# Two transformer blocks on one core: mean squares of the new residual as wide products in four column groups, inverse roots spread by transposes

## The chip, the core and the metric

The kernel runs on one core of one Trainium2 chip. The metric is the device time of one execution in microseconds (us). Engines: PE is TensorE (matmuls; PEld its weight loads), DVE is VectorE, ACT is ScalarE, POOL is GpSimd, SP is SyncE.

## What is computed

Two blocks follow each other on 1024 tokens of 1024 channels, in fp32. The first mixes by retention and a state space model, the second by a bidirectional scan and a pooling mixer; each ends with an MLP of hidden size 4096. What matters here is the part around each of the four residual additions:

```python
x = x + rmsnorm(mix, norm_mix_post[i])
h = rmsnorm(x, norm_mlp_pre[i])
m = jnp.square(jax.nn.relu(h @ w_ff1[i])) @ w_ff2[i]
x = x + rmsnorm(m, norm_mlp_post[i])

def rmsnorm(x, g):
    xf = x.astype(jnp.float32)
    y = xf * lax.rsqrt(jnp.mean(xf * xf, axis=-1, keepdims=True) + NORM_EPS) * g.astype(jnp.float32)
```

The second block has the same shape, with a shift and a scale on the normalised input and a gate on the addition. So at a residual addition two norms follow each other: that of the branch's output, and that of the new residual, which feeds the next product. After the last addition nothing follows.

## The kernel before, in words

**Layout.** Activations lie by feature: a tile is 128 channels (partitions) x tokens, and 8 tiles (KT) hold the 1024 channels. Tokens are taken in two halves of 512 (h = 0, 1). A norm over channels is therefore a sum over partitions and tiles, which PE does with a column of 1/1024 (`mean_col`).

**Products.** A large product is made from three products of split operands (`products`, L203 to L207: high by high, low by high, high by low, in fp32r). POOL splits each weight tile (L194, L196) that SP's queue loads, and a semaphore `w_split` releases it to PE. A "tile" below is one such weight tile for one half of the tokens: 24 products of 512 columns; half a tile is 12.

**A residual addition** is written in the class `Turn` (L1037 on), for each half h:
- `sums_pe` (L1051): four matmuls of one column from `acc`, which DVE has summed up (`add_dve`, L1126); ACT takes the root (L1095), DVE the reciprocal (L1130) into `rcol`, four columns of 128 tokens.
- `row_pe` and `spread_pe` (L1059): each column of `rcol` is broadcast and multiplied by the identity (L1063), so that every partition holds the row of inverse roots in PSUM bank 6+h. I call this a spread.
- `residual_dve` (L1136): for each of 8 tiles scale (L1142) and add to x (L1145); ACT squares the new x (`square_new_act`, L1104) into `mix`.
- `sums_new_pe` (L1071, matmul L1077): for each of the 8 tiles wait for its square, then four matmuls with the 128x128 square as the stationary operand and `mean_col` as one moving column. 32 matmuls a half, here done in two bursts of 16. They add into four columns of PSUM bank 4+h.
- root, reciprocal, `row_new_pe` (L1082, a spread again), then `split_dve` (L1161): the normed x is scaled (L1168), ACT makes its high part (`high_act`), DVE its low part (L1156 or L1159). The next product reads these.

**Order.** PE's order is written out by hand. Of the four turns three have a following norm. Five half turns lie inside other products and are called sites:

| site | where | bursts of `sums_new_pe` |
|---|---|---|
| A | first block's mixer, half 0, `output_halves_pe` (L1209) | in the middle of tiles m=3 and m=4 of half 1 |
| B | opening of the first MLP, half 1, `half_step` in `mlp_phase` | middle of first-layer tile 3, end of second-layer tile 0 |
| C | close of the first MLP, half 0, `half_step` | as B |
| D | second block's mixer, half 0, `output_halves_pe` | as A |
| E | opening of the second MLP, half 1, `half_step` | as B |

At A and D the spread `row_new_pe` stands at the end of tile m=4, at B, C and E at the end of second-layer tile 1. The half 1 at C stands alone in the tail of the first MLP. The last turn has no following norm; its last spread is in the tail of the kernel.

**Beside it.** DVE and ACT run orders of their own (`output_halves_act`, `output_halves_dve`, `half_step`), each in program order: a wait holds all behind it. At D the residual x is loaded by an ACT-issued DMA after the last take of half 0 (`load_x`). Other spreads of the same form: L363 and L421 (eight columns, phase 1, L421 three times), L1349 (eight, phase 2), L1973 (two), L2618 (sixteen, second block's mixer). Transposes are in use elsewhere (L375 among others). L405 is a plain fp32 product of 512 columns; L488 and L438 are fp32 products whose outputs alternate between two groups of 64 array columns, and two groups of 64 array rows.

Of the kernel before, what the change touches and what calls it, by code (L numbers as in the profile page):

```python
# [12 lines left out]
P = 128  # L13
D_MODEL = 1024
SEQ = 1024
KT = D_MODEL // P
# [125 lines left out]
def open_kit(nc, ctx, d):  # L142
    k = Kit()

    def sb(name, shape, dt=F32):
        return ctx.enter_context(nc.sbuf_tensor(name, shape, dt))

    def sem(name):
        return ctx.enter_context(nc.semaphore(name))

    k.wstream = d.wstream
    k.ps = ctx.enter_context(nc.psum_tensor("ps", [P, 8, HALF], F32))
    k.w_raw = sb("w_raw", [P, 2, KT * P])
    k.w_hi, k.w_lo = sb("w_hi", [P, 2, KT * P], F32R), sb("w_lo", [P, 2, KT * P], F32R)
    k.a_at = nc.sbuf_base
    k.a_hi, k.a_lo = sb("a_hi", [P, KT, SEQ], F32R), sb("a_lo", [P, KT, SEQ], F32R)
    k.mats = sb("mats", [P, 6, P])
    k.vecs = sb("vecs", [P, VEC_COLS])
    k.zeros = sb("zeros", [P, 1])
    k.mean_col, k.head_col, k.eps = sb("mean_col", [P, 1]), sb("head_col", [P, 1]), sb("eps", [P, 1])  # L160
    k.c_silu = sb("c_silu", [P, KT, 2])
    k.ada_w = sb("ada_w", [P, KT * P])
    k.ada = sb("ada", [P, 48, 2])
    k.mod = sb("mod", [P, 8, KT])
    k.md = sb("md", [P, 48, 2])
# [66 lines left out]
def phase1(nc, k, d):  # L232


    with ExitStack() as ctx:
# [103 lines left out]
        def _(pe):  # L339
# [22 lines left out]
            for c in range(NC):  # L362
                ins = pe.matmul(Xf[1][:, c * P:(c + 1) * P], rcol[:, c:c + 1].broadcast_to([P, P]), ident,  # L363
                                start=True, stop=True)
            ins.then_inc(rstd_row, 1)
# [51 lines left out]
            def spread(p):  # L417
                job(p, RSTD)
                pe.wait_ge(inv_ready, p + 1)
                for c in range(NC):  # L420
                    ins = pe.matmul(Xf[region(p, RSTD)][:, c * P:(c + 1) * P], rcol[:, c:c + 1].broadcast_to([P, P]), ident,  # L421
                                    start=True, stop=True)
                ins.then_inc(k.aux_done, 1)
# [266 lines left out]
        def _(dve):  # L690
# [3 lines left out]
            dve.wait_ge(ones_set, 1)  # L694
            ch.link(dve.memset(k.head_col[:, :], 1.0 / HEAD_DIM))
            dve.memset(k.eps[:, :], EPS).then_inc(ones_set, 1)
            for buf in (pw[:, 1, 0, :], rot[:, 1, :, 0], decay8[:, :, 0], xp[:, :, :, 0], mT[:, :, :]):
# [334 lines left out]
HC = NC // 2  # L1032


class Turn:
# [4 lines left out]
    def __init__(self, nc, ctx, name, k, w, gain, following=None, loads=False):  # L1040
        self.k, self.w, self.gain, self.following = k, w, gain, following
        self.x_loaded = ctx.enter_context(nc.semaphore(f"{name}_x_loaded")) if loads else None
        s = signals(nc, ctx, name, "sq added sums root inv row scaled x_new sq_new summed root_new inv_new row_new "
                                   "raw hi lo")
# [4 lines left out]
        self.raw, self.hi, self.lo = (s[n] for n in ("raw", "hi", "lo"))  # L1049

    def sums_pe(self, pe, h):  # L1051
# [7 lines left out]
    def spread_pe(self, pe, h):  # L1059
        k, w = self.k, self.w  # L1060
        for c in range(HC):
            at = h * HC + c
            ins = pe.matmul(k.ps[:, 6 + h, c * P:(c + 1) * P], w.rcol[:, at:at + 1].broadcast_to([P, P]),  # L1063
                            k.mats[:, IDENT, :], start=True, stop=True)
        return ins
# [5 lines left out]
    def sums_new_pe(self, pe, h, ts):  # L1071
        k, w = self.k, self.w
        for t in ts:
            pe.wait_ge(self.sq_new, h * KT + t + 1)
            for c in range(HC):
                at = (h * HC + c) * P
                ins = pe.matmul(k.ps[:, 4 + h, c:c + 1], w.mix[:, t, at:at + P], k.mean_col[:, :],  # L1077
                                start=t == 0 and c == 0, stop=t == KT - 1, skip_group_check=True)
        if KT - 1 in ts:
            ins.then_inc(self.summed, 1)  # L1080

# [19 lines left out]
    def square_new_act(self, act, t, h):  # L1101
        w = self.w
        act.wait_ge(self.x_new, h * KT + t + 1)
        act.activation(w.mix[:, t, half_of(h)], w.x[:, t, half_of(h)], ACT.Square).then_inc(self.sq_new, 1)  # L1104

    def root_new_act(self, act, h):
# [102 lines left out]
def output_halves_pe(pe, k, turn, n0, parts, ready=None):  # L1209
# [19 lines left out]
    for h in range(2):  # L1229
        for m in range(0 if h else 2, KT):  # L1230
            half_tile(h, m, 0)
            if h and m == 1:
                turn.row_pe(pe, 0)
            if h and m == 3:
                turn.sums_new_pe(pe, 0, range(KT // 2))
            if h and m == 4:
                turn.sums_new_pe(pe, 0, range(KT // 2, KT))
            half_tile(h, m, 1)
            if h and m == 0:
                turn.sums_pe(pe, 0)  # L1240
            if h and m == 4:
                turn.row_new_pe(pe, 0)


def output_halves_act(act, turn, take, load_x=lambda h: None):
# [13 lines left out]
    for t in range(6, KT):  # L1259
        turn.square_new_act(act, t, 0)  # L1260
    turn.root_new_act(act, 0)
    take(4, 1)
# [49 lines left out]
def phase2(nc, ctx, k, d, w, turn):  # L1312
# [21 lines left out]
    def tensor(pe):  # L1334
# [11 lines left out]
        def spread():  # L1346
            pe.wait_ge(s["inv"], 1)
            for c in range(NC):
                ins = pe.matmul(Xf[1][:, c * P:(c + 1) * P], rcol[:, c:c + 1].broadcast_to([P, P]), k.mats[:, IDENT, :],  # L1349
                                start=True, stop=True)  # L1350
            ins.then_inc(s["row"], 1)
# [114 lines left out]
def mlp_phase(nc, ctx, k, d, w, base, name, before, turn, ada=False, out=None):  # L1466
# [56 lines left out]
    def tensor(pe):  # L1523
        def second_layer(t, q, banks, ready):
# [15 lines left out]
        def half_step(first, h, other):  # L1540
# [21 lines left out]
            for t in range(HID):  # L1562
# [3 lines left out]
                pe.wait_ge(xs[q], out_uses(first, h) + t // 2)  # L1566
                second_layer(t, q, ([(k.ps[:, 2 * q + h, :], cols)], [(X[q][:, h, :], cols)]), g0)\
                    .then_inc(k.tile_done, 1)
                if other and other.following and t == 0:
# [26 lines left out]
        if turn.following:  # L1596
            turn.sums_new_pe(pe, 1, range(KT))
            turn.row_new_pe(pe, 1)

    def scalar(act):  # L1600
# [17 lines left out]
        def half_step(first, h, other, own):  # L1618
# [259 lines left out]
def phase4(nc, k, d, v):  # L1878

    with ExitStack() as ctx:  # L1880
# [39 lines left out]
        def _(pe):  # L1920
# [51 lines left out]
            for c in range(CC):  # L1972
                ins = pe.matmul(row[:, c * P:(c + 1) * P], rcol[:, c:c + 1].broadcast_to([P, P]), ident,  # L1973
                                start=True, stop=True)
            ins.then_inc(s["row"], 1)
# [567 lines left out]
def phase6(nc, ctx, k, d, w, turn):  # L2543
# [41 lines left out]
    def tensor(pe):  # L2585
# [28 lines left out]
        def spread(g):  # L2614
            pe.wait_ge(s["inv"], g + 1)
            for c in range(NC):
                at = g * NC + c
                ins = pe.matmul(Xf[g][:, c * P:(c + 1) * P], w.rcol[:, at:at + 1].broadcast_to([P, P]), ident,  # L2618
                                start=True, stop=True)
            ins.then_inc(s["row"], 1)  # L2620
# [322 lines left out]
```

## Time and profile before

| | |
|---|---|
| median of 3 runs | 2998.44 us (2996.73 to 3002.3) |
| span of the profiled execution, first to last instruction | 3000.6 us; no other time of that execution is given |
| PE busy | 2811.3 us, 94% |
| DVE, ACT, POOL busy | 1690.2 us (56%), 614.2 us (20%), 979.5 us (33%) |
| mean granted TensorE clock over the span | 0.960 |

How to read it. An instruction's record on PE runs from its start to its modelled end, so matmuls in a row overlap: what a row costs is the distance to the next start. A timeline row is start, length, engine, line, operation, out<-in, partitions x elements, count (a row with a count spans all its instructions), and in brackets the idle time before it with what ended that. A row of stretches gives the stretch, its length, and the busy time of PE, PEld, DVE, ACT and POOL with their counts, then the granted clock of TensorE (1.00 is 2.4 GHz, 0.50 is 1.2 GHz), the DMA share and GB/s. A row of waits names who waited for whom, the total in us, the times and the longest.

### The profile page before, as it was taken

The numbers are of one execution on the slowest core, as the hardware profiler recorded it, in microseconds if no ns is written. First come the engines' busy times: TensorE is split into PE (matmuls) and PEld (weight loads), VectorE is DVE, ScalarE is ACT, GpSimd is POOL, SyncE is SP. The second block draws the span as 40 slices with busy tenths as digits, with TensorE's granted clock in tenths as the row PEclk, the third lists the DMA queues.
The fourth block names the chain that finished last, engine by engine and source line by source line (L and its number), as shares of the span: only waits on it lengthen the run. The fifth ranks groups of instructions, "written<-read, shape, count | busy, mean of one in ns | idle before, by whom it ended". The sixth has DMA issues, their size and how long they took to land. (4 is left out here: it accounts for less than half of the span.)

```text
span 3000.6 us, 33788 instructions
## 1 busy us (share of the span) xinstructions
PE 2811.3 (94%) x13102; PEld 2284.2 (76%) x13102; DVE 1690.2 (56%) x2244; ACT 614.2 (20%) x990; POOL 979.5 (33%) x515
## 2 busy tenths in 40 slices
PE   7899999999999999969878998889999999999997
PEld 6788878878888888858765775567787888888885
DVE  8787535746655556766556966765066322222247
ACT  3223232210111000232320005543022100011101
POOL 2122215553333333511211331002454533333343
PEclk9999999999999999969997998999999999999998
DMA  3111232223322223230011332131232211111123
GB/s 132 36 50 51 66 112 85 85 85 99 98 91 88 93 92 99 84 100 22 29 35 45 123 113 92 57 139 58 64 105 92 74 46 49 49 49 49 49 67 101
DMA packets 88346, 228.83 MB, mean 76 GB/s; under 512 B 27504, under 2 KB 30576, under 8 KB 88240
## 3 DMA queue, kind: packets, MB, share of 16 engines
q1 hardware_dynamic: 52240, 172.67, 17.7%
q10 hardware_dynamic: 36000, 54.69, 5.9%
q8 instruction: 73, 1.20, 0.2%
q14 instruction: 33, 0.27, 0.0%
HBM read 197.84 MB, written 28.31 MB: 75 GB/s over the span
## 5 line engine op out<-in xcount | busy, mean ns | idle before, releaser
L194 POOL CAST w_hi<-w_raw 128x1024 fp32r<-128x1024 f32 x254 | 284.0, 1118 | 1959.5 <-PE ps L207 1948.2
L203 PE MATMUL ps<-a_hi,w_hi 128*128 128x512 f32 x2080 | 692.2, 401 | 45.5 <-PEq L2754 18.9
L196 POOL TENSOR_TENSOR w_lo<-w_raw,w_hi 128x1024 fp32r<-128x1024 f32 x254 | 692.5, 2726 | 20.3
L205 PE MATMUL ps<-a_lo,w_hi 128*128 128x512 f32 x2080 | 677.4, 394 | 0.0
L207 PE MATMUL ps<-a_hi,w_lo 128*128 128x512 f32 x2080 | 676.4, 393 | 0.0
L203 PEld LDWEIGHTS ps<-a_hi,w_hi 128*128 128x128 f32 x2080 | 391.8, 191 | 133.5 <-issue 29.9
L207 PEld LDWEIGHTS ps<-a_hi,w_lo 128*128 128x128 f32 x2080 | 395.4, 190 | 85.4
L205 PEld LDWEIGHTS ps<-a_lo,w_hi 128*128 128x128 f32 x2080 | 396.0, 190 | 83.7
L205 PE MATMUL ps<-g_b,w_hi 128*128 128x512 f32 x1216 | 418.2, 395 | 0.0
L203 PE MATMUL ps<-g_b,w_hi 128*128 128x512 f32 x1088 | 370.4, 398 | 6.1 <-DVE g_b L1733 6.1
L207 PE MATMUL ps<-g_b,w_lo 128*128 128x512 f32 x1088 | 366.3, 394 | 0.0
L205 PEld LDWEIGHTS ps<-g_b,w_hi 128*128 128x128 f32 x1216 | 231.5, 190 | 51.1
L203 PEld LDWEIGHTS ps<-g_b,w_hi 128*128 128x128 f32 x1088 | 206.5, 190 | 53.1 <-DVE g_b L1733 9.8
L207 PEld LDWEIGHTS ps<-g_b,w_lo 128*128 128x128 f32 x1088 | 206.4, 190 | 46.6
L1813 DVE TENSOR_TENSOR tmp_b<-tmp_b 128x1024 f32<-128x1024 f32 x48 | 59.1, 1230 | 302.9 <-ACT tmp_b L1692 302.9
L1692 ACT ACTIVATE tmp_b<-ps 128x1024 f32<-128x1024 f32 x48 | 49.3, 1027 | 860.7 <-PE ps L207 860.7
L1826 DVE TENSOR_TENSOR mix_b<-mix_b,ps 128x1024 f32<-128x1024 f32 x48 | 58.6, 1220 | 243.9 <-PE ps L207 243.9
L1815 DVE TENSOR_TENSOR g_b<-tmp_b,g_b 128x1024 fp32r<-128x1024 f32 x48 | 106.4, 2218 | 54.2 <-ACT g_b L1696 54.2
L1126 DVE TENSOR_TENSOR acc_b<-acc_b,tmp_b 128x512 f32<-128x512 f32 x56 | 82.6, 1475 | 28.9 <-ACT tmp_b L1090 26.0
L2162 DVE SCALAR_TENSOR_TENSOR cv<-raw,vecs,cv 128x1284 f32<-128x1284 f32 x48 | 82.0, 1708 | 5.3 <-DVE cv L2160 0.6
L2331 PE MATMUL ps<-steps,mats 128*128 128x512 f32 x128 | 66.0, 675 | 15.4 <-DVE pad L2515 15.4
L1805 DVE SCALAR_TENSOR_TENSOR ada_sum_m<-ada_w,c_silu,ada_sum_m 128x128 f32<-128x128 f32 x252 | 74.6, 344 | 3.0
(415 smaller groups left out, 3053.6 us busy)
## 6 DMA issues: line engine op xcount, KB each, us to landing
w_raw<-in_wstream SPq DMA_DIRECT2D x254, 512.0 KB, 3.5
ada_w<-in_ada_w ACTq DMA_DIRECT2D x25, 512.0 KB, 3.5
ada_w_m<-in_ada_w ACTq DMA_DIRECT2D x25, 512.0 KB, 3.5
y_by_token<-y ACTq DMA_DIRECT2D x12, 512.0 KB, 3.4
x_res_b<-in_xT SPq DMA_DIRECT2D x2, 2048.0 KB, 11.4
x_block<-x_res_b SPq DMA_DIRECT2D x16, 256.0 KB, 3.3
z_rows<-ada_w ACTq DMA_DIRECT2D x8, 512.0 KB, 2.7
u_rows<-pad ACTq DMA_DIRECT2D x8, 512.0 KB, 4.6
```

The lines of the kernel that those rows point to most:

```text
L194: pool.tensor_copy(k.w_hi[:, s, :], k.w_raw[:, s, :]).then_inc(k.w_high, 1)
L196: pool.tensor_tensor(k.w_lo[:, s, :], k.w_raw[:, s, :], k.w_hi[:, s, :].bitcast(F32), ALU.subtract).then_inc(k.w_split, 1)
L203: pe.matmul(o, w_hi, a_hi[:, c], start=first, stop=False)
L205: pe.matmul(o, w_hi, a_lo[:, c], start=False, stop=False)
L207: ins = pe.matmul(o, w_lo, a_hi[:, c], start=False, stop=last)
L1126: dve.tensor_tensor(w.acc[:, cols], w.acc[:, cols], w.tmp[:, t % 2, cols], ALU.add).then_inc(self.added, 1)
L1805: ins = dve.scalar_tensor_tensor(out=sums, in0=weights, scalar=k.c_silu[:, kt, c:c + 1], in1=sums, op0=ALU.mult, op1=ALU.add)
L1813: tt(w.tmp[:, t % 2, :], w.tmp[:, t % 2, :], w.tmp[:, t % 2, :], ALU.mult).then_inc(s["square"], 1)
L1815: tt(w.g_lo[:, t, :], w.tmp[:, t % 2, :], w.g_hi[:, t, :].bitcast(F32), ALU.subtract)\
L1826: tt(w.mix[:, 2 * t, :], w.mix[:, 2 * t, :], pair[q], ALU.add).then_inc(k.pair_free[q], 1)
L2162: ins = stt(out=cv[:, q, :], in0=raw[:, m:m + CONV_COLS], scalar=tap(m), in1=cv[:, q, :], op0=ALU.mult, op1=ALU.add)
L2331: ins = pe.matmul(X[j % 2][:, h, :], k.mats[:, (TRI_GT, TRI_LT)[r], :], steps[r][g][:, half_of(h)], start=r == 0, stop=r == 1)
```

## The change

It does four things. `sums_new_pe` makes, for each square, one product with `mean_col` broadcast to 32 columns as the stationary operand and the 512 tokens as moving columns; tile t writes the partitions 32g to 32g+31 of PSUM bank 4+h, g = t mod 4, so that tiles t and t+4 add up there. ACT then copies the bank to `acc` (`parts_act`), and `fold_new_pe` sums over the partitions by four one-column matmuls with a column of 4/128. At A and D the two bursts become one in the middle of tile m=4, the fold stands at the end of m=4, and the spread moves to the middle of m=5; at B, C and E the bursts stay, the fold goes into the middle of second-layer tile 1, and the spread stays at its end. The half 1 at C keeps the old form (`tail_sums_pe`). All spreads become transposes.

```diff
+    k.fold_col = sb("fold_col", [P, 1])
...
             for c in range(NC):
-                ins = pe.matmul(Xf[1][:, c * P:(c + 1) * P], rcol[:, c:c + 1].broadcast_to([P, P]), ident,
-                                start=True, stop=True)
+                ins = pe.transpose(Xf[1][:, c * P:(c + 1) * P], rcol[:, c:c + 1].broadcast_to([P, P]),
+                                   ident)
...
             ch.link(dve.memset(k.head_col[:, :], 1.0 / HEAD_DIM))
+            ch.link(dve.memset(k.fold_col[:, :], GROUPS_PE / P))
...
+GROUPS_PE = 4
...
         for c in range(HC):
             at = h * HC + c
-            ins = pe.matmul(k.ps[:, 6 + h, c * P:(c + 1) * P], w.rcol[:, at:at + 1].broadcast_to([P, P]),
-                            k.mats[:, IDENT, :], start=True, stop=True)
+            ins = pe.transpose(k.ps[:, 6 + h, c * P:(c + 1) * P], w.rcol[:, at:at + 1].broadcast_to([P, P]),
+                               k.mats[:, IDENT, :])
...
     def sums_new_pe(self, pe, h, ts):
         k, w = self.k, self.w
         for t in ts:
+            g = t % GROUPS_PE
+            pe.wait_ge(self.sq_new, h * KT + t + 1)
+            ins = pe.matmul(k.ps[32 * g:32 * (g + 1), 4 + h, :], k.mean_col[:, :].broadcast_to([P, 32]),
+                            w.mix[:, t, half_of(h)], start=t < GROUPS_PE, stop=t >= KT - GROUPS_PE)
+        if KT - 1 in ts:
+            ins.then_inc(self.parted, 1)
+
+    def fold_new_pe(self, pe, h):
+        k, w = self.k, self.w
+        pe.wait_ge(self.part_out, h + 1)
+        for c in range(HC):
+            at = (h * HC + c) * P
+            ins = pe.matmul(k.ps[:, 4 + h, c:c + 1], w.acc[:, at:at + P], k.fold_col[:, :], start=True, stop=True)
+        ins.then_inc(self.summed, 1)
+
+    def tail_sums_pe(self, pe, h):
+        k, w = self.k, self.w
+        for t in range(KT):
             pe.wait_ge(self.sq_new, h * KT + t + 1)
             for c in range(HC):
                 at = (h * HC + c) * P
                 ins = pe.matmul(k.ps[:, 4 + h, c:c + 1], w.mix[:, t, at:at + P], k.mean_col[:, :],
                                 start=t == 0 and c == 0, stop=t == KT - 1, skip_group_check=True)
-        if KT - 1 in ts:
-            ins.then_inc(self.summed, 1)
+        ins.then_inc(self.summed, 1)
...
+    def parts_act(self, act, h):
+        k, w = self.k, self.w
+        act.wait_ge(self.parted, h + 1)
+        act.activation(w.acc[:, half_of(h)], k.ps[:, 4 + h, :], ACT.Copy).then_inc(self.part_out, 1)
...
-            if h and m == 3:
-                turn.sums_new_pe(pe, 0, range(KT // 2))
             if h and m == 4:
-                turn.sums_new_pe(pe, 0, range(KT // 2, KT))
+                turn.sums_new_pe(pe, 0, range(KT))
+            if h and m == 5:
+                turn.row_new_pe(pe, 0)
             half_tile(h, m, 1)
             if h and m == 0:
                 turn.sums_pe(pe, 0)
             if h and m == 4:
-                turn.row_new_pe(pe, 0)
+                turn.fold_new_pe(pe, 0)
...
+    turn.parts_act(act, 0)
     turn.root_new_act(act, 0)
...
             for half, kt in FIRST_ORDER if t == 0 else NEXT_ORDER:
+                if between and half and kt == 0:
+                    between()
...
+                follows = other and other.following and t == 1
+                second_layer(t, q, ([(k.ps[:, 2 * q + h, :], cols)], [(X[q][:, h, :], cols)]), g0,
+                             (lambda: other.fold_new_pe(pe, 1 - h)) if follows else None).then_inc(k.tile_done, 1)
...
-            turn.sums_new_pe(pe, 1, range(KT))
+            turn.tail_sums_pe(pe, 1)
...
             if other and other.following:
+                other.parts_act(act, o)
                 other.root_new_act(act, o)
```

The same replacement of `pe.matmul` by `pe.transpose` is made at L421, L1349, L1973 and L2618.

## Rows read from the trace of the kernel before

**Rows 1.** The page: busy time of the engines, and the granted clock by slices.

```profile
PE 2811.3 (94%) x13102; PEld 2284.2 (76%) x13102; DVE 1690.2 (56%) x2244; ACT 614.2 (20%) x990; POOL 979.5 (33%) x515
...
PEclk9999999999999999969997998999999999999998
```

**Rows 2.** Groups of instructions by line and shape, PE.

```profile
L1077 PE MATMUL ps<-mean_col,mix_b 128*128 128x1 f32 x384 | 53.2, 272 | 6.8 <-ACT mix_b L1104 6.8
```

**Rows 3.** Timeline of PE at site B.

```profile
571.19 0.41 PE L205 MATMUL ps<-a_lo,w_hi 128*128 128x512 f32 x1
571.42 0.60 PE L207 MATMUL ps<-a_hi,w_lo 128*128 128x512 f32 x1
...
574.80 0.42 PE L205 MATMUL ps<-g_b,w_hi 128*128 128x512 f32 x1
...
580.66 3.63 PE L1077 MATMUL ps<-mean_col,mix_b 128*128 128x1 f32 x32
584.15 0.48 PE L203 MATMUL ps<-g_b,w_hi 128*128 128x512 f32 x1
```

**Rows 4.** Timeline of PE at site A: its first burst and its spread.

```profile
507.79 4.81 PE L1077 MATMUL ps<-mean_col,mix_b 128*128 128x1 f32 x32
...
527.99 1.05 PE L1063 MATMUL ps<-mats,rcol_b 128*128 128x128 f32 x8
```

**Rows 5.** Waits of PE at sites D and E.

```profile
PE ps L1077 <- ACT mix_b L1104: 4.6, 2, 2.8
```

**Rows 6.** Timeline of PE in phase 1: wide, column-grouped and row-grouped products, transposes.

```profile
138.45 1.88 PE L405 MATMUL ps<-raw,mats 128*128 128x512 f32 x4
139.77 1.03 PE L203 MATMUL ps<-a_hi,w_hi 128*128 128x512 f32 x2
...
160.24 1.93 PE L438 MATMUL ps<-gg,bb 64*16 64x128 f32 x32
162.11 2.05 PE L421 MATMUL ps<-mats,rcol 128*128 128x128 f32 x16
...
175.89 1.97 PE L488 MATMUL ps<-u_grp,hT 128*64 128x128 f32 x32
177.79 0.73 PE L203 MATMUL ps<-a_hi,w_hi 128*128 128x512 f32 x2
...
183.37 1.03 PE L375 MATMUL ps<-mats,kT 128*128 128x128 f32 x8
```

**Rows 7.** Stretches: behind E's burst; around L488, eight transposes, one sum.

```profile
2279.70:2283.50 3.80, 3.80 (x9) 2.95 (x10) 2.80 (x5) 0.16 (x1) 0.00 (x0) 0.50 0.00 0
...
175.89:177.79 1.90, 1.90 (x34) 1.73 (x33) 1.76 (x4) 0.00 (x0) 0.00 (x0) 1.00 1.01 362
183.30:184.40 1.10, 1.10 (x10) 1.03 (x9) 1.07 (x2) 0.78 (x1) 0.74 (x1) 1.00 0.05 15
492.20:493.03 0.83, 0.83 (x10) 0.81 (x8) 0.00 (x0) 0.60 (x1) 0.52 (x1) 1.00 0.61 237
```

**Rows 8.** Timeline of DVE and PE at site A, behind the spread.

```profile
547.44 3.67 DVE L1126 TENSOR_TENSOR acc_b<-acc_b,tmp_b 128x512 f32<-128x512 f32 x2
...
551.17 1.05 PE L1056 MATMUL ps<-mean_col,acc_b 128*128 128x1 f32 x8
```

**Rows 9.** Timeline of DVE, PE and ACT at site D.

```profile
2199.65 0.75 DVE L1142 SCALAR_TENSOR_TENSOR mix_b<-mix_b,mod,ps 128x512 f32<-128x512 f32 x1 [2.43 <-DMA x_res_b<-x_block]
...
2208.66 2.73 PE L1077 MATMUL ps<-mean_col,mix_b 128*128 128x1 f32 x24
...
2215.66 0.68 DVE L1126 TENSOR_TENSOR acc_b<-acc_b,tmp_b 128x512 f32<-128x512 f32 x1
...
2222.16 1.14 ACT L1104 ACTIVATE mix_b<-x_res_b 128x512 f32<-128x512 f32 x2
...
2231.42 1.05 PE L1063 MATMUL ps<-mats,rcol_b 128*128 128x128 f32 x8
```

**Rows 10.** Timeline of PE in the tail of the first MLP.

```profile
1307.38 2.08 PE L1063 MATMUL ps<-mats,rcol_b 128*128 128x128 f32 x8 [0.65 <-DVE rcol_b L1130]
```

More of the change, by code:

```diff
@@ L420, in spread @@
                 for c in range(NC):
-                    ins = pe.matmul(Xf[region(p, RSTD)][:, c * P:(c + 1) * P], rcol[:, c:c + 1].broadcast_to([P, P]), ident,
-                                    start=True, stop=True)
+                    ins = pe.transpose(Xf[region(p, RSTD)][:, c * P:(c + 1) * P], rcol[:, c:c + 1].broadcast_to([P, P]),
+                                   ident)
                 ins.then_inc(k.aux_done, 1)
@@ L1043, in __init__ @@
         s = signals(nc, ctx, name, "sq added sums root inv row scaled x_new sq_new summed root_new inv_new row_new "
-                                   "raw hi lo")
+                                   "raw hi lo parted part_out")
         self.sq, self.added, self.sums, self.root, self.inv, self.row = (
@@ L1049, in __init__ @@
         self.raw, self.hi, self.lo = (s[n] for n in ("raw", "hi", "lo"))
+        self.parted, self.part_out = s["parted"], s["part_out"]
     def sums_pe(self, pe, h):
@@ L1348, in spread @@
             for c in range(NC):
-                ins = pe.matmul(Xf[1][:, c * P:(c + 1) * P], rcol[:, c:c + 1].broadcast_to([P, P]), k.mats[:, IDENT, :],
-                                start=True, stop=True)
+                ins = pe.transpose(Xf[1][:, c * P:(c + 1) * P], rcol[:, c:c + 1].broadcast_to([P, P]),
+                                  k.mats[:, IDENT, :])
             ins.then_inc(s["row"], 1)
@@ L1523, in tensor, with second_layer @@
     def tensor(pe):
-        def second_layer(t, q, banks, ready):
+        def second_layer(t, q, banks, ready, between=None):
             for half, kt in FIRST_ORDER if t == 0 else NEXT_ORDER:
+                if between and half and kt == 0:
+                    between()
                 if t == 0 and (half == 0 or kt == HID - 1):
@@ L1566, in half_step @@
                 pe.wait_ge(xs[q], out_uses(first, h) + t // 2)
-                second_layer(t, q, ([(k.ps[:, 2 * q + h, :], cols)], [(X[q][:, h, :], cols)]), g0)\
-                    .then_inc(k.tile_done, 1)
+                follows = other and other.following and t == 1
+                second_layer(t, q, ([(k.ps[:, 2 * q + h, :], cols)], [(X[q][:, h, :], cols)]), g0,
+                             (lambda: other.fold_new_pe(pe, 1 - h)) if follows else None).then_inc(k.tile_done, 1)
                 if other and other.following and t == 0:
@@ L1972, in _ @@
             for c in range(CC):
-                ins = pe.matmul(row[:, c * P:(c + 1) * P], rcol[:, c:c + 1].broadcast_to([P, P]), ident,
-                                start=True, stop=True)
+                ins = pe.transpose(row[:, c * P:(c + 1) * P], rcol[:, c:c + 1].broadcast_to([P, P]),
+                                   ident)
             ins.then_inc(s["row"], 1)
@@ L2617, in spread @@
                 at = g * NC + c
-                ins = pe.matmul(Xf[g][:, c * P:(c + 1) * P], w.rcol[:, at:at + 1].broadcast_to([P, P]), ident,
-                                start=True, stop=True)
+                ins = pe.transpose(Xf[g][:, c * P:(c + 1) * P], w.rcol[:, at:at + 1].broadcast_to([P, P]),
+                                   ident)
             ins.then_inc(s["row"], 1)
```

## The prediction

> **What bounds the kernel now.** The page comes first: TensorE (PE) is busy 94% of the span, and the line of granted clocks is 9 or more in nearly every slice [rows 1]. So PE time sets the end in most stages, and an edit is worth what it takes off PE's queue, unless another engine's chain is late there. Next, the groups of matmuls by line: L1077, the mean squares of the new residual, has 384 instructions [rows 2]. The code issues 192 such matmuls, so an fp32 matmul is two instructions, here called passes. The last 64 passes are at C's tail and stay; 320 passes in ten bursts of 32 at sites A to E are replaced.
>
> The timeline at site B shows what a burst costs. 32 passes run from 580.66 to the next product at 584.15: 3.5 us. Behind the other burst of this site the products start every 0.23 us up to 571.42 and then take 3.38 us for the eight steps to 574.80, where 8 x 0.23 = 1.84 would do: 1.5 us lost, 1.6 with the edges, at the lower clock level of 1.2 GHz [rows 3]; behind a burst at E the granted clock is 0.50 for a whole such stretch [rows 7]. I found the slow stretch behind all ten bursts. Seven of the ten bursts last 3.5; the first at A runs 4.8 us [rows 4] (4.7 to the next product), and the first at D and at E also wait for a square, 4.6 us together, D 2.8 and E 1.8 [rows 5]. Removed, per site: A 4.7 + 3.5 + 2 x 1.6 = 11.4; B and C 2 x (3.5 + 1.6) = 10.2 each; D 10.2 + 2.8 + 0.9 (passes at the low clock) = 13.9; E 10.2 + 1.8 + 0.9 = 12.9. Sum 58.6 us.
>
> **The new products.** There are 8 per site, with 32 stationary and 512 moving columns, so 16 passes. Four fp32 passes of 512 columns on the whole array take 1.32 us to the next product (138.45 to 139.77), and their record spans 1.88, less 0.59 for one: 0.43 us a pass, so 0.107 for 128 columns. Side by side: 32 passes of 128 columns that alternate between two groups of 64 array columns take 1.90 us (175.89 to 177.79), not 32 x 0.107 = 3.4 [rows 6]; the granted clock there is 1.00 [rows 7]. So column groups do overlap. Four groups are not in the trace. Bounds for eight products: all four overlap, 4 steps x 0.43 = 1.7; none does, 16 x 0.43 = 6.9. I take the overlap, the nearest row being L488's, plus a rim of 0.3 for changing the shape (1.90 there, where 16 steps of 0.107 are 1.7, and a slower product behind it): 2.0 us at A and D, where the eight come together; 1.2 per burst of four at B, C and E. I put no clock loss behind them: bursts of 1.9 us with wide moving operands kept 1.00 [rows 7].
>
> **The fold** adds eight one-column passes, like the sums of L1056: 0.83 us at clock 1.00 [rows 7], so 0.8 per site. Before it ACT copies 128x512 out of PSUM, as long as an ACT square of that size (1.14 for two) [rows 9], and after it come a root and a reciprocal of four columns. PE runs half a tile (12 products, 2.8 us) between the sums and the fold, and another between the fold and the spread; these hide them. If they did not, the spread would wait for the rest. Behind the later reciprocal at C two DVE adds are queued, 0.7 us each [rows 9], and the take after them waits for a tile that ends 2.8 us after the fold. The extra memset is outside the path: nothing.
>
> **Site by site.**
> B: 10.2 - 1.2 - 1.6 - 0.8 = 6.6; the second burst has 0.4 more, because its last square would now be late (it ends as the old burst starts). C the same: 6.6. Behind C's spread DVE's chain sets the end of the tail, and it starts that much earlier.
>
> A: from the first burst at 507.79 to the spread at 527.99 are 20.2 us [rows 4]. Afterwards it is two half tiles (5.6), the sums 2.0, half a tile 2.8, the fold 0.8, half a tile 2.8: 14.0. The spread is 6.2 earlier, though PE saved 8.6, since it now stands half a tile later in PE's order. What is late next is DVE: its split and adds follow the spread and end at 551.1, and PE's next sums start at 551.17 [rows 8]. So they move by 6.2, and PE waits the other 2.4 there. A = 6.2; a fall of the clock in that wait would take 1.6 of it.
>
> D: the residual chain on DVE starts when the transfer of x lands, at 2199.65, and ends with an add that starts at 2215.66; then come the take of tile 3 (0.7), its square on ACT (0.6) and the last two squares (1.1) [rows 9]: about 2218.8. PE, at 2208.66 before the first burst, now reaches the sums at 2214.2 and waits 4.6. The spread comes at 2218.8 + 0.5 + 2.8 + 0.8 + 2.8 = 2225.7 against 2231.4 [rows 9]: 5.7 earlier, less about half of 1.6 for a likely low clock: 5.0.
>
> E: the first burst cost 3.5 + 1.8 + 0.9 + 1.6 = 7.8. Its first three products now are done at once, so the wait for the fourth square takes in the three quarters of the old burst before it: 2.7 + 1.8 = 4.5, then 0.9 for the last product and half of 1.6: 6.2, 1.6 saved. The second burst saves 5.1 - 1.6 = 3.5, the fold costs 0.8: 4.3.
>
> Sum: 6.2 + 6.6 + 6.6 + 5.0 + 4.3 = 28.7 us.
>
> **The spreads.** A transpose is one pass where the matmul was two. Eight transposes span 1.03 us, the sixteen passes of an eight-column spread 2.05 [rows 6]: 1.0 saved. Five such groups (L363, L421 three times, L1349) give 5.0, the sixteen columns of L2618 about 1.7, the two of L1973 0.2. Of the four-column spreads the eight that lie in PE's way (two each at A, B and C, one each at D and E, where the other is hidden by the landing of x) give 0.4 each: 3.2. Three stand in the tails at the low clock, 2.08 us for one [rows 10], half of it saved: 3.1. Sum 13.2.
>
> A rule of the Trainium skill speaks against this part. Eight transposes in a row leave the granted clock at 1.00 [rows 7]. The Trainium skill, "TensorE: Matmul & The Clock Gate", Part 4, says that the full clock does not engage for transposes, which would not count as PE work. By the row the clock costs nothing; by that rule the spreads would be followed by slow stretches. The trace speaks against it for eight, and our groups are no longer than sixteen.
>
> Total 28.7 + 13.2 = 41.9 us. The profiled execution spans 3000.6 us, 2.2 above the median 2998.44 of the three runs; the gain is taken off the median: **2956.5 us**. Own range of this case: 2945, if A's wait (2.4), D's wait and clock (5.4), E's slow stretch (0.8) and the rims (8 x 0.3) all vanish; 2966, if A's wait lowers the clock (1.6), the late squares cost 0.4 at B, C and E and the spreads outside A to E are hidden by other waits (6.9).
>
> **The rivals.**
> Groups that start in program order (0.14). If the second pass of a product holds back the next product's first, eight products take 9 steps of 0.43 and four take 5: 2 x 2.1 + 6 x 1.3 = 12 us more, 2969. For it: L488 has two groups and would look alike. Against: L438 issues four passes in a row on the same array rows, and its 32 take 1.87 us (160.24 to 162.11) [rows 6], where strict order needs 25 x 0.107 = 2.7. The Trainium skill, same page, Part 3, states that matmuls start and end strictly in order; by that rule this rival is what happens, and L438's row disagrees.
>
> The change doesn't do what it says: the groups don't overlap (0.08). 6.9 in place of 1.7 at A and D, 3.4 in place of 0.9 per burst elsewhere: 5 x 5.2 = 26 us of the gain gone, 2983. Against: L488.
>
> Transposes lower the clock (0.04). The eight spreads in PE's way and the seven longer ones would each be followed by a stretch like that of rows 3: about 16 x 1.6 = 26 us of the gain gone, 2983.
>
> Slower (0.05). The products run one after another and the engine falls to 1.2 GHz within each burst, as it did behind the one-column bursts. A pass is then 0.86 us: 80 x 0.86 = 69, the folds 4, slow stretches 16, together 89 against 58.6, less 13.2 from the spreads: 17 slower, 3015. It decides from about 0.65 us a pass (80 x 0.65 + 4 + 16 is what is removed and saved, 72). For it: only 32 of 128 array columns work. Against: the clock of 1.00 at L488 with 64.
>
> No change (0.03): a pass near that 0.65.
>
> **How the numbers follow.** This kernel's measurement tells about 0.2%, 6 us, from no change. Forecast 0.66, with 2956.5 its value; it and the first rival, 2969 with some 6 us of its own, hold 0.80, so the range is 2945 to 2975. Faster by over 0.2%: 0.66 + 0.14 + 0.08 + 0.04 = 0.92; within 0.03; slower 0.05.
>
> **What would show it.** Right: eight products done in about 2 us at A, four in about 1.2 at B and C, the first product behind them at steps of 0.23; folds of 0.8; PE waiting some 2 us for DVE ahead of A's next sums, and some 4 us for a square inside D's burst; four transposes in about 0.45. Wrong: starts of the new passes 0.43 apart one by one, steps of 0.43 between the products that follow, or slow stretches behind transposes.

## The result and the profile after

| | before | changed |
|---|---|---|
| median | 3000.37 us (2996.73 to 3004.1, 4 runs) | 2978.34 us (2976.99 to 2979.18, 4 runs) |
| span of the profiled execution | 3000.6 us | 2975.2 us |
| mean granted clock | 0.960 | 0.966 |

The ratio is 0.9934, 95% interval 0.9919 to 0.9949: faster by 22 us, where 42 were forecast, and outside the range of 2945 to 2975. The new products do what the forecast says. Over half of the missing time is lost elsewhere: in the bodies of the two MLPs, the long stretches between their opening and their close, in which the change touches no instruction.

Page of the changed kernel, busy time and granted clock [rows 1]:

```profile
PE 2779.6 (93%) x12788; PEld 2225.1 (75%) x12788; DVE 1688.6 (57%) x2245; ACT 617.3 (21%) x995; POOL 981.8 (33%) x515
...
PEclk9999999999999999969898998999999999999998
```

Groups of matmuls by line. L1081 takes the place of L1077 [rows 2], L1091 is the fold, L1068 the spread:

```profile
L1081 PE MATMUL ps<-mix_b,mean_col 128*32 128x512 f32 x80 | 14.0, 648 | 2.9 <-ACT mix_b L1126 2.9
L1068 PE MATMUL ps<-mats,rcol_b 128*128 128x128 f32 x56 | 9.9, 307 | 1.8 <-DVE rcol_b L1157 1.8
L1091 PE MATMUL ps<-fold_col,acc_b 128*128 128x1 f32 x40 | 4.7, 240 | 0.0
```

Timeline of PE at site A, then B [rows 3, 4]:

```profile
508.11 1.92 PE L1081 MATMUL ps<-mix_b,mean_col 128*32 128x512 f32 x16
509.96 0.50 PE L204 MATMUL ps<-g_b,w_hi 128*128 128x512 f32 x1
...
512.87 0.95 PE L1091 MATMUL ps<-fold_col,acc_b 128*128 128x1 f32 x8
513.67 0.48 PE L204 MATMUL ps<-a_hi,w_hi 128*128 128x512 f32 x1
...
516.52 0.60 PE L1068 MATMUL ps<-mats,rcol_b 128*128 128x128 f32 x4
...
563.08 0.50 PE L204 MATMUL ps<-g_b,w_hi 128*128 128x512 f32 x1 [2.37 <-DVE g_b L1765]
...
564.22 0.63 PE L206 MATMUL ps<-g_b,w_hi 128*128 128x512 f32 x1
564.65 0.63 PE L208 MATMUL ps<-g_b,w_lo 128*128 128x512 f32 x1
565.20 1.94 PE L1081 MATMUL ps<-mix_b,mean_col 128*32 128x512 f32 x8
567.07 0.63 PE L204 MATMUL ps<-g_b,w_hi 128*128 128x512 f32 x1
```

Eight products take 1.85 us (508.11 to 509.96): their 16 passes start four at a time, 7 ns apart, and the fours 0.43 apart. The first burst at B takes 1.00. The fold takes 0.80 and is not waited for. At B something new stands: PE waits 2.37 for DVE's low part of a hidden tile, and the products behind it, 0.43 from 564.22 to 564.65, and the second burst, 1.87, run at the lower clock (granted 0.50 over the burst).

Stretches of the changed kernel, behind the products at A and from B's spread on [rows 7]:

```profile
509.96:514.00 4.04, 4.04 (x26) 3.45 (x23) 0.72 (x2) 0.75 (x2) 0.83 (x1) 1.00 0.41 130
...
573.79:577.00 3.21, 3.21 (x17) 2.69 (x16) 2.96 (x5) 1.00 (x2) 2.82 (x2) 1.00 0.00 0
```

The clock stays at 1.00 behind the wide products and behind four transposes.

**Where the time went.** The starts of the sums (L1056, now L1061) and of the spreads cut the span into the same stretches in each kernel. The third column is the experiment with the old addresses, below.

| stretch | before | changed | old addresses | gain of changed | forecast |
|---|---|---|---|---|---|
| start to the sums ahead of A | 492.21 | 487.21 | 486.66 | 5.0 | 5.0 |
| A, to the next sums | 58.96 | 50.08 | 49.84 | 8.9 | 6.2 + 0.8 |
| B, to its last spread | 40.21 | 36.50 | 36.40 | 3.7 | 6.6 + 0.8 |
| body of the first MLP, to C's sums | 649.88 | 655.77 | 649.36 | -5.9 | 0 |
| C, to its last spread inside products | 40.23 | 35.30 | 36.32 | 4.9 | 6.6 + 0.8 |
| C's tail and the mixer, to D | 911.63 | 908.34 | 908.64 | 3.3 | 4.0 |
| D and E, to E's last spread | 108.62 | 97.16 | 99.46 | 11.5 | 9.3 + 0.8 |
| body of the second MLP | 634.03 | 639.45 | 633.58 | -5.4 | 0 |
| last turn, to its second sums | 47.54 | 49.02 | 48.67 | -1.5 | 0 |
| end | 17.3 | 16.4 | 17.2 | 0.9 | 1.0 |

The gains sum to 25.4, the difference of the two spans. Four kernels that share the instructions of the first stretch (before, two copies of it with unused bytes in front of the work space, here called padded, and the products alone, all below) took 489.0 to 492.2 in it, so single executions differ by some 3 us; likewise the last turn took 50.6 and 50.1 in the padded copies. The two bodies stand out, and they need a cause. Groups of products in 700 to 1180 us of the first MLP, before:

```profile
L205 PE MATMUL ps<-g_b,w_hi 128*128 128x512 f32 x362 | 112.2, 391 | 0.0
...
L205 PE MATMUL ps<-a_lo,w_hi 128*128 128x512 f32 x320 | 98.9, 390 | 0.0
```

and changed:

```profile
L206 PE MATMUL ps<-g_b,w_hi 128*128 128x512 f32 x350 | 110.4, 397 | 0.0
...
L206 PE MATMUL ps<-a_lo,w_hi 128*128 128x512 f32 x325 | 100.9, 391 | 0.0
```

The first layer (moving operand a_lo) is as before; every second-layer product (g_b) has a longer record. From start to start, over some 3,300 products, g_b steps 233.6 ns where it stepped 229.1; a_hi and a_lo stay at 227.5. POOL's splits are not the cause: g_b steps 233.7 ns while POOL works and 233.5 while it does not. What the two operands differ in is their place: `fold_col` is allocated ahead of the work space, takes a slot of 32 bytes in each partition, and moves g from byte 100544 to 100576. a_hi lies ahead of it and has not moved.

### The profile page after: what moved, and what is told of

Same layout as the page of the kernel before. It is cut to its first block and busy times, and to the rows that moved or that the text cites. A ratio compares the mean times of both kernels' runs of the same rounds, so it can differ in the third digit from the quotient of the medians.

```text
span 2975.2 us, 33166 instructions
## 1 busy us (share of the span) xinstructions
PE 2779.6 (93%) x12788; PEld 2225.1 (75%) x12788; DVE 1688.6 (57%) x2245; ACT 617.3 (21%) x995; POOL 981.8 (33%) x515
## 5 line engine op out<-in xcount | busy, mean ns | idle before, releaser
L1837 DVE SCALAR_TENSOR_TENSOR ada_sum_m<-ada_w_m,c_silu,ada_sum_m 128x128 f32<-128x128 f32 x252 | 74.7, 346 | 3.0
## 6 DMA issues: line engine op xcount, KB each, us to landing
x_res_b<-in_xT SPq DMA_DIRECT2D x2, 2048.0 KB, 11.5
```

Of the source, the lines that this page charges most:

```text
L1837: ins = dve.scalar_tensor_tensor(out=sums, in0=weights, scalar=k.c_silu[:, kt, c:c + 1], in1=sums, op0=ALU.mult, op1=ALU.add)
```

## The experiments

**Old addresses.** `fold_col` shares the slot of `eps`:

```diff
-    k.mean_col, k.head_col, k.eps = sb("mean_col", [P, 1]), sb("head_col", [P, 1]), sb("eps", [P, 1])
-    k.fold_col = sb("fold_col", [P, 1])
+    k.mean_col, k.head_col = sb("mean_col", [P, 1]), sb("head_col", [P, 1])
+    eps_fold = sb("eps_fold", [P, 2])
+    k.eps, k.fold_col = eps_fold[:, 0:1], eps_fold[:, 1:2]
```

> The changed kernel with its one new column put into the padding of the slot of eps, so that everything behind it lies at the byte address it had before. Theory (address): the new column moved the hidden activations g, the residual x and the rest of the work space by 32 bytes, from 100544 (a multiple of 64) to 100576 (not one), and the products whose moving operand is g_b step 233.5 ns in place of 229.2 for that reason alone. Then the steps go back to 229, the two MLPs no longer lose 5 to 6 us each, and the time is 11 to 15 us under that of the changed kernel, 2963 to 2967. Rival (timing): the longer steps come from what runs beside the products, now that PE is earlier. Then nothing changes: 2978, steps of 233.

Measured: 2966.14 us, ratio 0.9885 (0.9866 to 0.9904); g_b steps 229.1 and the bodies are back (table). Same groups:

```profile
L207 PE MATMUL ps<-g_b,w_hi 128*128 128x512 f32 x348 | 107.6, 390 | 0.0
...
L207 PE MATMUL ps<-a_lo,w_hi 128*128 128x512 f32 x334 | 104.4, 390 | 0.0
```

12.2 us under the changed kernel, and 12.3 in the two bodies of the traces; the instructions differ in the addresses of their operands alone.

**The reverse**, on the kernel before: `+    sb("unused", [P, 1])` behind `eps`.

> The kernel before with one unused column of 32 bytes at the place of the new column; no instruction differs. Address theory: the g_b products step 233.5 ns and the time is 11 to 15 us above that of before, 3011 to 3015. Timing rival: no change, 3000.

Measured: 3012.53, ratio 1.005 (1.0032 to 1.0067), steps of 233.4, bodies of 656.24 and 639.96. One unused column costs 14.5 us, 12.3 of them in the two bodies. The timing rival falls.

**64 bytes later**: `fold_col` as `[P, 16]`.

> The changed kernel with the new column in a slot of 64 bytes, so that g lies at 100608, a multiple of 128 (before: of 64, not of 128). Address theory with 64 as the measure: as with the column in the padding, 2963 to 2967, g_b steps of 229. With 128 as the measure (a_hi, which lies at a multiple of 128, steps 227.4): g_b steps 227.4 too and some 5 us less again, about 2960. Timing rival: 2978.

Measured: 2970.45, ratio 0.9906 (0.9889 to 0.9922), steps 232.9, bodies 654.03 and 640.50. A multiple of 128 is as slow as a multiple of 32: neither measure that I had offered holds. The time is 7.9 us under the changed kernel's although the bodies are as slow; by the traces most of it lies ahead of A (2.1), in C's tail and the mixer (2.5) and at D and E (1.0), and its cause is open. So totals alone do not settle what an address costs; the steps and the bodies do.

**192 bytes later**: old addresses plus `sb("unused", [P, 48])`.

> The changed kernel with the new column in the padding of the slot of eps and 192 unused bytes behind, so that g lies at 100736. Seen so far, by the address modulo 256: 192 gives steps of 229.1 ns (before, and the column in the padding), 224 gives 233.5, 0 gives 232.9; a_hi at 128 steps 227.4. If the address modulo 256 is what counts, 128 gives 227.4 to g_b too and 3,400 products less 1.7 ns: 5 to 6 us under the 2966 of the same kernel at the old address. If only the distance from the old address counts (rival), steps stay above 232 and the time is 2978; if multiples of 64 are what counts but not of 128, 2966.

Measured: 2955.07 (2951.04 to 2960.25), ratio 0.9857 (0.9835 to 0.9879); steps 226.9, bodies 645.74 and 630.15. That is 11.1 us under the same kernel at the address of before, 7.0 of them in the bodies. The same groups:

```profile
L208 PE MATMUL ps<-a_lo,w_hi 128*128 128x512 f32 x342 | 107.1, 389 | 0.0
...
L208 PE MATMUL ps<-g_b,w_hi 128*128 128x512 f32 x342 | 105.3, 389 | 0.0
```

**192 bytes later in the kernel before**, nothing else.

> The kernel before with 192 unused bytes, so that g lies at 100736, and nothing else. Address theory: 3,400 products less 2.2 ns are 7.4 us: 2991, or 2987 if all of the 11 us seen with the changed order are due to the address. Rival (the 11 us were mostly of the changed order): under 3 us, 2996.

Measured: 2991.49, ratio 0.9976 (0.9966 to 0.9986): 7.2 us, near the 7.5 that 3,400 products less 2.2 ns make.

**a_hi moved instead**: of the 192 unused bytes 96 go ahead of a_hi, so that g stays at 100736.

> The kernel with g at 100736, but a_hi and a_lo moved by 96 bytes, from 128 to 224 modulo 256, where g_b stepped 233.5 ns. If the address modulo 256 sets the step of any moving operand: the a_hi and a_lo products, some 6,000, step 233 in place of 227.2, up to 36 us more, 2991; g_b stays at 226.9. Rival (something else about g): a_hi stays at 227, 2955.

Measured: 2993.99 in one run. Now a_hi and a_lo step 233.5, and g_b 227.3:

```profile
L209 PE MATMUL ps<-g_b,w_hi 128*128 128x512 f32 x356 | 109.7, 390 | 0.0
...
L209 PE MATMUL ps<-a_lo,w_hi 128*128 128x512 f32 x321 | 101.3, 397 | 0.0
```

The effect belongs to any moving operand, not to g.

**Four more places of g**: in place of 192 unused bytes 96, 128, 160 and 224.

> The changed kernel with g at 100640, 32 modulo 256; the MLP stretches (last spread at B to C's sums, last spread at E to the last turn's sums) took 1283 us together with g at 192, 1295 at 224 and at 0, 1276 at 128. If a distance from 128 sets the step, whichever the side: 96 away, as 224 (1295). If only multiples of 64 step fast and 0 is an exception: 1295 too. If the odd multiples of 64 are what is fast (128 is even, 192 odd; unlikely) nothing is told here: 1276 to 1295.

> g at 100672, 64 modulo 256. By the distance from 128, as 192: 1283. If the step rises steadily from 128 through 192, 224 and 0 to the next 128: above 1295.

> g at 100704, 96 modulo 256. By the distance from 128: between 128 and 192, 1276 to 1283. If an address that is not a multiple of 64 is slow as such: 1295.

> g at 100768, 160 modulo 256. By the distance from 128: as at 96, 1276 to 1283. If an address that is not a multiple of 64 is slow as such: 1295.

Measured, one run each: 2974.56, 2977.15, 2974.49, 2982.65 us; steps 234.2, 233.4, 233.3 and 233.4. All four are slow; a rule by the distance from 128 falls too.

**Weights moved along**: 96 unused bytes ahead of the weight buffers, so that w_hi, w_lo, a_hi, a_lo and g all move together.

> 96 unused bytes ahead of the weight buffers: w_hi and w_lo, a_hi and a_lo, and g now all lie at 224 modulo 256 (in the fast version all at 128). If the moving operand's own address sets the step: a_hi, a_lo and g_b all step 233 to 234, 9,400 products by 6 to 7 ns, about 60 us over 2955, 3010 to 3015. If its place relative to the stationary operand does (rival): all step 227 and the time stays at 2955. Only g_b slow, or only a_hi, would speak against both.

Measured: 2953.86 in one run; all three operands step 226.9 to 227.2, bodies 645.76 and 630.18:

```profile
L209 PE MATMUL ps<-g_b,w_hi 128*128 128x512 f32 x346 | 106.5, 389 | 0.0
...
L209 PE MATMUL ps<-a_lo,w_hi 128*128 128x512 f32 x338 | 105.5, 389 | 0.0
```

So it is the distance between the moving operand and the stationary one that counts, and the 128 of the tables above was fast because the weights lay at 128 as well. All places, by that distance modulo 256:

| distance of g_b from w_hi, bytes modulo 256 | step, ns | two MLP bodies together, us |
|---|---|---|
| 0 (192 bytes later, changed, before and with nearer steps; all moved along) | 226.9 to 227.0 | 1275.9 to 1277.4 |
| 32 | 233.4 | 1296.0 |
| 64 (before; old addresses; the two halves alone) | 229.1 | 1282.9 to 1285.2 |
| 96 (changed; before with one column) | 233.4 to 233.6 | 1295.2 to 1296.2 |
| 128 | 232.9 | 1294.5 |
| 160 | 234.2 | 1296.6 |
| 192 | 233.4 | 1294.5 |
| 224 | 233.3 | 1294.3 |

**The two halves of the change alone**, both at the old addresses: first the kernel before with its six spreads as transposes, then the changed kernel with its spreads as matmuls.

```diff
-            ins = pe.matmul(k.ps[:, 6 + h, c * P:(c + 1) * P], w.rcol[:, at:at + 1].broadcast_to([P, P]),
-                            k.mats[:, IDENT, :], start=True, stop=True)
+            ins = pe.transpose(k.ps[:, 6 + h, c * P:(c + 1) * P], w.rcol[:, at:at + 1].broadcast_to([P, P]), k.mats[:, IDENT, :])
```

> The kernel before with only the spreads made transposes, all addresses as before. The forecast's term: 13.2 us less, 2987. Rival (hidden): the spreads of phases 1 and 2 gave 5.0 in the trace of the changed kernel, the tails 2.8, D's projection 1.4, and those at A, B, C and E wait on DVE anyway: about 9 less, 2991. Rival (clock, the rule of the Trainium skill on transposes): slow stretches behind each, 13 more, 3013.

Measured: 2994.99 against 2998.07, ratio 0.9989 (0.9979 to 0.9999): 3.1 us, less than either the forecast's term or the rival that some spreads are hidden, and not the loss of the clock rival.

> The changed kernel with the addresses of before (the new column in the padding of the slot of eps) and the spreads as matmuls again: the wide products, the folds and the new places alone. Forecast's term for the sites: 28.7 us under before, 2969. Rival (the transposes do more than their own 3.1 us of the run with transposes only, since with the products PE is no longer covered by the waits that hid them): both together gave 32, and the trace of the changed kernel has about 8 us of spreads, so 24 under before, 2974.

Measured: 2972.92, ratio 0.9914 (0.9896 to 0.9933): 25.7 us of the 28.7. The transposes on top (2966.14) are worth 6.8 by the medians; the runs do not overlap (2963.12 to 2967.93 against 2969.89 to 2977.05), but the two intervals together leave the size open by some 8 us.

**Pairs in one column group.**

```diff
-            g = t % GROUPS_PE
+            g = t // 2
...
-                            w.mix[:, t, half_of(h)], start=t < GROUPS_PE, stop=t >= KT - GROUPS_PE)
+                            w.mix[:, t, half_of(h)], start=t % 2 == 0, stop=t % 2 == 1)
```

> The changed kernel with the addresses of before and the square of tile t going to column group t // 2 in place of t mod 4, so that two products in a row use the same group. If a pass that waits for its group holds back those behind it: eight products take 13 steps of 0.43, 5.6 in place of 1.85 us at A and D, and four take 7, 3.0 in place of 1.0, at B, C and E; 2 x 3.7 + 6 x 2.0 = 19 more, less what waits hide: 2978 to 2985. If passes of a free group go ahead (rival): eight as before, four in 1.7: 5 more, 2971.

Measured: 2963.47, ratio 0.9876 (0.9856 to 0.9896). Timeline of PE at A and at the two bursts of B:

```profile
507.49 1.94 PE L1082 MATMUL ps<-mix_b,mean_col 128*32 128x512 f32 x16
...
509.36 0.51 PE L205 MATMUL ps<-g_b,w_hi 128*128 128x512 f32 x1
...
551.80 1.92 PE L1082 MATMUL ps<-mix_b,mean_col 128*32 128x512 f32 x8
...
553.65 0.50 PE L205 MATMUL ps<-a_hi,w_hi 128*128 128x512 f32 x1
...
564.33 1.92 PE L1082 MATMUL ps<-mix_b,mean_col 128*32 128x512 f32 x8
```

Eight products still take 1.87 us, and their 16 passes start four at a time, 13 ns apart; four take 1.85, their passes two at a time: the sizes that the rival gives. A record does not name its group, but in the order of the kernel's text strict starts would take 5.6 and 3.0, so a pass of a free group goes ahead of earlier passes that wait for theirs. The 5 us that the longer bursts of four should cost did not appear. At B the first burst is 0.85 longer, and the wait for g_b behind it shrank from 2.4 to 1.9 us; the second takes 1.87 as before, now at a granted clock of 1.00 in place of 0.50. That the total is even 2.7 lower is within the spread of the runs; their mean clock is 0.967, that of the runs at the old addresses 0.9635.

**Nearer steps.** At A and D the fold stands in the middle of the second half of m=4 and the spread at its end; at B, C and E the second four products move into second-layer tile 1, DVE's hidden tile 3 goes ahead of residual tile 6, and ACT's high part of that tile ahead of its square of tile 6 (the edits of ACT and of `half_tile` itself are left out here):

```diff
-            half_tile(h, m, 1)
+            half_tile(h, m, 1, (lambda: turn.fold_new_pe(pe, 0)) if h and m == 4 else None)
...
             if h and m == 4:
-                turn.fold_new_pe(pe, 0)
+                turn.row_new_pe(pe, 0)
...
+                             {(1, 0): lambda: other.sums_new_pe(pe, 1 - h, range(KT // 2, KT)),
+                              (1, 2): lambda: other.fold_new_pe(pe, 1 - h)} if follows else None)\
...
-                other.residual_dve(dve, range(5, 7), o)
+                other.residual_dve(dve, range(5, 6), o)
             square(3)
             low(3)
...
-                other.residual_dve(dve, range(7, KT), o)
+                other.residual_dve(dve, range(6, KT), o)
```

> The changed kernel with the addresses of before and the steps of a site nearer together: at A and D the fold in the middle of the second half of tile m=4 and the spread at its end; at B, C and E the second four products in the middle of second-layer tile 1, the fold six products behind, the spread at its end as before, and DVE's square and low part of hidden tile 3 ahead of residual tiles 6 and 7. Theory (DVE late): in the changed kernel PE waits 2.4 us for g_b at B and at C with 0.9 of low clock behind, 1.6 for a_lo at B, and some 4 for a_lo behind D; nearer steps take these away: 6 to 10 us under 2966, 2956 to 2960. Rival: the waits move to the squares of the second four products or to a_lo, and the time stays at 2966.

Measured: 2958.08, ratio 0.9864 (0.9844 to 0.9884), 8 us under the same addresses. Waits of PE in 540 to 578 us, and the second burst at B:

```profile
PE ps L205 <- DVE g_b L1769: 1.8, 1, 1.8
...
568.06 1.06 PE L1082 MATMUL ps<-mix_b,mean_col 128*32 128x512 f32 x8
...
569.06 0.50 PE L205 MATMUL ps<-g_b,w_hi 128*128 128x512 f32 x1
```

The wait for g_b only shrinks, from 2.4 to 1.8, but the burst runs at full clock again, 1.00 in place of 1.87. By stretches, against the old addresses: B 0.5, C 0.5, D and E 3.6, the last turn 3.0, where DVE's new order works too (a PE wait of 3.1 for g_b stands there in before, 1.8 now). The last turn's gain is clear: 45.7 us, where the kernels with the changed kernel's order took 48.45 to 50.15. That of D and E is not: 95.9, where those kernels took 96.1 to 99.5. Some 5 more in the mixer's stretch are not of the edits, and the mean clock of these runs is higher too, 0.966 against 0.9635; so the 8 us can't be put down to the edits as a whole.

> Of the nearer steps only those at A and D (fold in the middle of the second half of m=4, spread at its end), addresses of before. At A PE waits only 0.6 us for DVE's sums, at D some 4 us for a_lo: 2.8 earlier at D and 0.6 at A give 3 of the 8 us, 2963. Rival (all of the 8 us are at B, C and E): 2966.

Measured, with the edits at A and D alone: 2963.64, ratio 0.9883 (0.9866 to 0.9899): 2.5 us under the old addresses. Its runs (2957.64 to 2968.2) enclose theirs (2963.12 to 2967.93), and D and E took 96.7, so the two expectations are not told apart.

**Both gains together.**

> The two gains seen so far together: the nearer steps at the sites (2958.1 at the old address) and g at 100736 (2955.1 with the changed kernel's order, 11.1 under the same order at the old address). If they add up: 2958.1 - 11.1 = 2947. Rival (faster products only lengthen the waits for DVE that the nearer steps had taken away): half of the 11 is lost, 2952.

Measured: 2949.74 (2948.99 to 2953.67), ratio 0.984 (0.9827 to 0.9854). It is the fastest version: 49 us under before, 29 under the changed kernel. Between the two expectations: 8.3 under the nearer steps at the old address, about the 7.5 that 3,400 products by 2.2 ns give (its bodies took 5.6 less); the 11 expected came from a median whose runs spread over 9 us.

## Why the prediction was wrong

**The step that failed** is "The extra memset is outside the path: nothing". The memset is, but its operand needs a place, and the place moves everything allocated behind it. That costs 12.2 us, over half of the 20 by which the gain falls short, and both directions of the experiment show it (12.2 back, 14.5 lost, 12.3 in the bodies each time). No rival of mine made steady products slower, so no part of the range covered it. The rest of the miss is in sizes: the spreads gave 6.8 on top of the products where 13.2 was forecast, the sites 25.7 where it was 28.7. Together 12.2 + 6.4 + 3.0 = 21.6 of the 21.8 us by which 2978.34 lies above 2956.5.

**The products** were right: 1.85 us for eight (2.0 forecast), 1.00 for four (1.2), a clock of 1.00 behind them, a fold of 0.80 (0.8). Alone they gave 25.7 of 28.7. That this sum came so near is partly luck: by the stretches of that run A gave 8.2 for 6.2, B 4.4 and C 3.6 for 6.6 each, D (to E's first sums) 2.2 for 5.0, and E 8.4 for 4.3. The rival that groups start in program order falls twice: four passes start 7 ns apart, and paired groups cost nothing at A. The Trainium skill, "TensorE: Matmul & The Clock Gate", Part 3, has matmuls start and end strictly in order; by the paired groups' 1.87 us they do not here, and the measurement decides.

**B and C were mis-sized**: 6.6 each, where the changed kernel gained 3.7 and 4.9 with their spreads. The step was "the second burst has 0.4 more, because its last square would now be late". What is late is another thing: g_b's low part. Timeline of DVE and POOL at B in the changed kernel:

```profile
557.76 2.73 POOL L197 TENSOR_TENSOR w_lo<-w_raw,w_hi 128x1024 fp32r<-128x1024 f32 x1
...
558.92 2.12 DVE L1172 TENSOR_TENSOR x_res_b<-x_res_b,mix_b 128x512 f32<-128x512 f32 x1
560.96 0.68 DVE L1761 TENSOR_TENSOR tmp_b<-tmp_b 128x512 f32<-128x512 f32 x1
...
562.34 0.69 DVE L1765 TENSOR_TENSOR g_b<-tmp_b,g_b 128x512 fp32r<-128x512 f32 x1 [0.69 <-ACT g_b L1664]
```

The square of hidden tile 3 stands behind two residual tiles in DVE's order, one of whose adds takes 2.12 us beside POOL's split where it takes 0.69 alone. PE, earlier by the first burst, waits, and its clock falls. With that tile ahead of residual tile 6 (the nearer steps) the wait was still 1.8, so DVE's order is part of the cause and not shown to be all of it. I followed the squares that PE's new products need, and not the other thing that DVE owes PE at that point.

**A was better** (8.9 for 7.0): PE waited 0.6 for the next sums, not 2.4, since DVE's chain from the spread to the last add took 20.8 us, not the 23.2 of before. Its stretched operations fell otherwise beside POOL's splits; that is read from the rows and was not tried. **D and E** together were near, 11.5 for 10.1 (9.2 at the old addresses), but by errors that offset each other: D gave 3.6 for 5.4 and E 7.8 for 4.7, each with its spreads. Timeline of PE at D, then E, in the changed kernel:

```profile
2194.60 0.48 PE L204 MATMUL ps<-xr_b,w_hi 128*128 128x512 f32 x1 [2.75 <-DVE mix_b L2772]
...
2199.12 2.91 PE L1081 MATMUL ps<-mix_b,mean_col 128*32 128x512 f32 x16
2201.96 0.51 PE L204 MATMUL ps<-xr_b,w_hi 128*128 128x512 f32 x1
...
2251.78 1.05 PE L1081 MATMUL ps<-mix_b,mean_col 128*32 128x512 f32 x2 [2.90 <-ACT mix_b L1126]
```

The 4.6 us for a square inside D's burst are not there: the burst takes 2.84, 1.0 more than at A. PE waits 2.75 earlier, for a take of DVE's, and the granted clock is 0.52 in the 3.1 us ahead of the sums; the residual chain started 7.8 us behind D's first sums, where it was 6.5 before. At E the wait for the fourth square is 2.9, where the working has 4.5; the rest of E's surplus was not traced.

**The spreads** were halved as forecast: eight columns from 1.70 to 0.79, four from 0.81 to 0.35, a tail's from 2.08 to 1.11. But the sum of 13.2 came out as 3.1 alone and 6.8 behind the products. The eight that stand in products, 3.2 of the sum, gave 0.2, 0.3 and 0.4 at A, B and C when made alone (two at each), which fits DVE's adds and low parts setting what follows them [rows 8]. Phases 1 and 2 gave some 4.5 of 5.0 by the traces (490.4 on average to the sums ahead of A in the four kernels with old spreads, 485.9 with transposes alone), C's tail and the mixer 1.8 of 4.0 when made alone, 3.3 in the changed kernel. These add up to more than the timed 3.1, whose interval ends at 6.3. What became of the rest stays open, with one lead.

The twelve runs with transposes alone had a mean granted clock of 0.957, the seventeen of the kernel before beside them 0.9605, and over 2995 us that difference is worth up to 10 us, an estimate from these numbers and as much as is missing. Whether the transposes cause it is not shown: the clock is 1.00 behind four of them at B, so the rival's slow stretch behind each spread falls, and with the products in place a kernel with transposes had 0.967 (the pairs) and the one without them 0.966. The Trainium skill, "TensorE: Matmul & The Clock Gate", Part 4, has the full clock not engage for transposes; the row of 1.00 disagrees for groups this short inside products.

## What to carry to other kernels

A new tensor is never free until you know what it moves: allocate it last or in a slot's padding, then compare the steady step of products that the change does not touch. Here the fp32r products step at some 227 ns when the moving operand starts a multiple of 256 bytes behind the weights, at 229.1 when it starts 64 bytes beyond such a place, and at 233 to 234 at the other six places tried, so lay both out together. And when PE gets faster at a point, list everything that the slower engine owes it there, in that engine's order, not only the operands of the new instructions.

## What the runs showed of the hardware

- The pace of an fp32r product of 128x128 weights and 512 columns depends on the byte distance between its two operands in a partition, by some 3% (226.9 to 234.2 ns); moving all of them by 96 bytes changes nothing (226.9). The eight distances tried are the multiples of 32 modulo 256; why 64 is better than the others but 0 is best is open. The Trainium skill, "SBUF — State Buffer", section "SBUF: two separate sides", holds that on the engine side TensorE never waits on anyone; no run here shows another engine being waited for (233.7 ns with POOL at work, 233.5 without), but the pace does depend on where TensorE's own two operands lie.
- Four column groups of 32 run side by side with fp32 passes (16 passes in 1.85 us, steps of 0.43), and PE goes past products in its order whose group is taken to one whose group is free (four products in two groups, paired: 1.85 us, not 3.0).
- A DVE add of two tensors of 128x512 takes 0.69 us alone and 2.12 beside POOL's split of weights, and ends 0.55 behind it (561.04 against 560.49); every such add of the changed kernel that starts inside a split ends 0.55 to 0.56 behind it. The Trainium skill, "SBUF — State Buffer", section "SBUF: two separate sides", has DVE and GpSimd share a pair of ports that one of them holds for a whole instruction; these rows agree.
